# The second halves of the prefix tiles and of the FFN output weights, subtracted on DVE instead of on GpSimd

### What is the reference?

```python
mod = (c_act @ w_ada + b_ada)                       # six vectors: sh1, sc1, gt1, sh2, sc2, gt2
h = rms_norm(x, g_mix) * (1.0 + sc1) + sh1
proj = h @ w_in                                     # cv, cg, q, k, v, og, a_low
u = causal_depthwise_conv(cv * sigmoid(cg), conv_w, conv_b)      # 31 taps, 512 channels
y_conv = silu(layer_norm(u, ln_g, ln_b))
log_a = log_sigmoid(a_low @ w_a2 + b_a2) / GATE_TAU
o = gla_chunked(q, k, v, log_a)                     # gated linear attention: a state runs over all earlier rows
y_gla = rms_norm(o, gla_norm_g) * silu(og)
x = x + gt1 * (concat(y_conv, y_gla) @ w_out)
h = rms_norm(x, g_ffn) * (1.0 + sc2) + sh2
x = x + gt2 * ((silu(gate) * up) @ w_ffn_out)       # gate, up = split(h @ w_ffn_in), 2816 wide
y = rms_norm(x, g_final) * (1.0 + scf) + shf
```

### What does the change do?

`BY_POOL` loses the 28 prefix tiles (`EARLIER`) and the 22 tiles `dn`; GpSimd keeps `FIRST[1:]`, `og2`, `og3`, every second tile of `WOUT`, `ga0` and `up0`. On GpSimd the calls for the moved tiles go. On DVE new calls of `second_part` appear: `xt{i+1}` in turn `i`, ahead of `e_ka`; `xn{i}` behind `e_dec` (in turn 13 ahead of `og0`); `dn0` ahead of `ffn_input(0)`. The calls for `dn1` to `dn21` (L1306, between `af` and `act_lo`) and for `xt0` (L1085) stand in DVE's program already and did nothing as long as the names were in `BY_POOL`.

```diff
@@ -84,7 +84,7 @@
 PLACE = {name: n for n, name in enumerate(STREAM)}
 RELEASED = {name: n + 1 for n, name in enumerate(USED)}
 
-BY_POOL = set(FIRST[1:] + EARLIER + GATES[2:] + WOUT[1::2] + ["ga0", "up0"] + [n for n in FFN if n[:2] == "dn"])
+BY_POOL = set(FIRST[1:] + GATES[2:] + WOUT[1::2] + ["ga0", "up0"])
 
 
 
@@ -535,7 +535,7 @@
             for n in range(AHEAD):
                 second_part(STREAM[n])
             for n, name in enumerate(FIRST):
-                if STREAM[n + AHEAD] in FIRST + ["xt0"]:
+                if STREAM[n + AHEAD] in FIRST:
                     second_part(STREAM[n + AHEAD])
                 if n == 3:
                     m0_p.wait(pool, f"sh1-{KD // 2 - 1}")
@@ -551,8 +551,6 @@
                     if j >= 2:
                         pool.wait_ge(ep_r, j)
                     pool.tensor_tensor(la_lo[:, j % 2], e_la[:, j % 2], la_hi[:, j % 2].bitcast(F32), ALU.subtract).then_inc(ep_gl, 1)
-                if i + 1 < PT:
-                    second_part(f"xt{i + 1}")
                 if i == 1:
 
                     gl_p.wait(pool, "diag1")
@@ -566,8 +564,6 @@
                     if j:
                         pool.wait_ge(es_p, j)
                     pool.tensor_tensor(e_ksum[:], e_ksum[:], e_dec[:, j % 2], ALU.add).then_inc(es_p, 1)
-                if i < PT:
-                    second_part(f"xn{i}")
                 if i >= PT - 1:
                     second_part(f"og{i - PT + 1}")
             for name in GATES[CT - 1:] + WOUT + FFN[:2]:
@@ -576,8 +572,6 @@
             for k in range(1, KD, 2):
                 h2_a.wait(pool, f"hi{k}")
                 h2_p.done(pool.tensor_tensor(h2_lo[:, k], h2t[:, k % 4], h2_hi[:, k].bitcast(F32), ALU.subtract), f"lo{k}")
-            for f in range(FT):
-                second_part(f"dn{f}")
             row_v.wait(pool, "gf")
             for n, h in QUARTER[:-1]:
                 x2_v.wait(pool, f"x{n}{h}")
@@ -1175,6 +1169,8 @@
                     earlier_gate(j)
                 if i > 1:
                     some_convolution(1)
+                if i + 1 < PT:
+                    second_part(f"xt{i + 1}")
                 if i < PT:
                     e_sq.wait(dve, "rstd", i)
                     through(dve, f"xt{i}")
@@ -1189,6 +1185,8 @@
                     own_picks(0, len(LEVELS))
                     earlier_gate(0)
                     own_diagonal()
+                if i == PT - 1:
+                    second_part(f"xn{i}")
                 if i in (PT - 1, PT):
                     second_part(f"og{i - PT + 1}")
                 else:
@@ -1198,6 +1196,8 @@
                     dve.wait_ge(ev_ka, j + 1)
                     dve.scalar_tensor_tensor(e_dec[:, j % 2], e_ka[:, j % 2, RANK:KA], valid[:, j:j + 1], e_dec[:, j % 2],
                                              ALU.mult, ALU.mult).then_inc(ev_k, 1)
+                if i < PT - 1:
+                    second_part(f"xn{i}")
                 for m, k in BESIDE_TILE.get(i, []):
                     vector_step(m, k)
                 if i in CONV_TILES:
@@ -1281,6 +1281,7 @@
                 h2_v.done(dve.tensor_scalar(h2t[:, k % 4], bank[1 + k // 2][:, k % 2 * OWN:(k % 2 + 1) * OWN],
                                             mods["gain2"][:, k:k + 1], mods["m_sh2"][:, k:k + 1], ALU.mult, ALU.add), f"t{k}")
 
+            second_part("dn0")
             ffn_input(0)
             ffn_input(1)
             for k in range(KD):
```

### Where does the old version spend its time?

One profiled execution on the slowest core, in us unless ns is written; L12 is line 12 of the kernel. 1 busy time (PEld: TensorE's weight loads), 2 busy tenths in 40 slices (PEclk: granted clock), 3 DMA queues, 4 the chain that ended last, 5 costly groups with the idle time before them and its releaser, 6 DMA issues.

```text
span 566.4 us, 9731 instructions; the slowest of 8 cores (557.8 to 566.4 us)
## 1 busy us (share of the span) xinstructions
PE 476.8 (84%) x2962; PEld 430.1 (76%) x2962; DVE 455.9 (80%) x538; ACT 273.9 (48%) x471; POOL 234.8 (41%) x125
## 2 busy tenths in 40 slices
PE   1727989957688988887798899889999999999991
PEld 0426989856577977776697777779999999999991
DVE  1787999976999799999969537677877886897567
ACT  1244684542455456545544663554444444435423
POOL 0156757603566465664543134243223223223223
PEclk9999998986786687878767879989999999999996
DMA  8999757174345546344232285168967995986501
GB/s 224 312 312 349 258 186 224 45 231 164 129 146 163 165 149 193 115 147 150 74 113 76 75 273 215 70 195 277 316 224 251 297 303 192 293 294 200 173 0 74
DMA packets 30147, 108.31 MB, mean 191 GB/s; under 512 B 3457, under 2 KB 4114, under 8 KB 29842
## 3 DMA queue, kind: packets, MB, share of 16 engines
q1 hardware_dynamic: 29106, 104.04, 56.7%
q10 hardware_dynamic: 992, 3.67, 2.0%
HBM read 106.64 MB, written 1.05 MB: 190 GB/s over the span
## 4 chain that ended last, share of the span: by engine, by line
PE 54%; DVE 17%; issue 12%; DMA 7%; ACT 5%; SPq 1%; DVEq 1%; POOLq 0%; ACTq 0%
PE bank L1715 21%; PE bank L1364 7%; PE bank L1366 7%; PE bank L1365 7%; DVE conv L1144 6%; DMA ada<-ada 4%; PE bank L1540 4%; DMA ada_sb<-ada 2%; DMA raw<-win 2%; PE bank L1515 1%; PE bank L1627 1%; DVE pacc L1068 1%; PE bank L1450 1%; DVE e_lo L1210 1%; DVE ql L1014 1%
## 5 line engine op out<-in xcount | busy, mean ns | idle before, releaser
L524 POOL TENSOR_TENSOR lo<-raw,hi 128x1024 fp32r<-128x1024 f32 x74 | 188.5, 2552 | 216.9 <-ACT hi L594 197.8
L594 ACT ACTIVATE hi<-raw 128x1024 fp32r<-128x1024 f32 x123 | 126.7, 1049 | 48.5 <-PE bank L1366 47.1
L1144 DVE SCALAR_TENSOR_TENSOR conv<-u,vecs_sb,conv 128x256 f32<-128x256 f32 x120 | 103.7, 913 | 0.0
L1715 PE MATMUL bank<-h_hi,hi 128*128 128x256 f32 x352 | 99.2, 282 | 3.1 <-DVE lo L903 2.5
L1715 PE MATMUL bank<-h_hi,lo 128*128 128x256 f32 x352 | 98.7, 280 | 0.0
L1715 PE MATMUL bank<-h_lo,hi 128*128 128x256 f32 x352 | 98.6, 280 | 0.0
L1308 DVE TENSOR_TENSOR act_lo<-af,act_hi 128x256 fp32r<-128x256 f32 x22 | 47.0, 2137 | 38.9 <-ACT act_hi L890 38.9
L1715 PEld LDWEIGHTS bank<-h_hi,hi 128*128 128x128 f32 x352 | 66.9, 190 | 4.8 <-issue 3.8
L903 DVE TENSOR_TENSOR lo<-raw,hi 128x1024 fp32r<-128x1024 f32 x49 | 62.6, 1311 | 8.4 <-ACT hi L594 8.4
L1715 PEld LDWEIGHTS bank<-h_lo,hi 128*128 128x128 f32 x352 | 67.3, 191 | 0.9
L1715 PEld LDWEIGHTS bank<-h_hi,lo 128*128 128x128 f32 x352 | 66.8, 190 | 0.0
(11 more groups left out here) (232 smaller groups left out, 1065.2 us busy)
## 6 DMA issues: line engine op xcount, KB each, us to landing
ada_sb<-ada SPq DMA_DIRECT2D x48, 512.0 KB, 5.2
raw<-wfi SPq DMA_DIRECT2D x44, 512.0 KB, 5.4
raw<-wfo SPq DMA_DIRECT2D x22, 512.0 KB, 5.6
raw<-win SPq DMA_DIRECT2D x21, 512.0 KB, 5.5
ada<-ada SPq DMA_DIRECT2D x16, 512.0 KB, 7.7
raw<-xt SPq DMA_DIRECT2D x14, 512.0 KB, 4.2
raw<-xn SPq DMA_DIRECT2D x14, 512.0 KB, 3.9
raw<-wout SPq DMA_DIRECT2D x8, 512.0 KB, 3.9
```

Source lines behind the costliest of these rows:

```text
L524: pool.tensor_tensor(lo[:, n % SPLIT], raw[:, n % RAW], hi[:, n % SPLIT].bitcast(F32), ALU.subtract).then_inc(split_lo_p, 1)
L594: act.activation(hi[:, n % SPLIT], raw[:, n % RAW], ACT.Copy).then_inc(split_hi, 1)
L1144: ins = dve.scalar_tensor_tensor(conv[:, j], u[:, j, k:k + OWN], tap, conv[:, j], ALU.mult, ALU.add)
L1715: ins = pe.matmul(bank[f % 3][:, o:o + OWN], w_part[:, s, c], h_part[:, k], start=o == k == n == 0, stop=k == KD - 1 and n == 2, skip_grou ...
```

### What were the times without the change?

| | |
|---|---|
| median of 3 runs (lowest, highest) | 563.66 us (563.23, 564.31) |
| span of the profiled execution, core 4, the slowest | 566.4 us |
| spans of the 8 cores in it | 557.8 to 566.4 us |
| busy: TensorE, DVE, ScalarE, GpSimd | 476.8, 455.9, 273.9, 234.8 us |
| GpSimd's subtractions of tiles (L524), 74 | 188.5 us, 2552 ns each |
| DVE's subtractions of tiles (L903), 49 | 62.6 us, 1311 ns each |
| DVE's convolution steps (L1144), 120 | 103.7 us, 913 ns each |

### What was expected?

DVE, stalled by GpSimd's instructions, was taken to bound the prefix loop, TensorE the FFN. 16.4 + 2.0 - 1.1 + 1.0 + 1.6 = 19.9 us less gave a median of 543.8 us, range 536 to 553.

### Did it help?

Run time went down by 4.6%.

The changed kernel takes 537.18 us (median of three executions; 536.36 to 540.42) against 563.47 us (563.23 to 564.31) for the kernel before on the same chip: a ratio of 0.954, 95% interval 0.9506 to 0.9575. The gain is 26.3 us; the forecast was 543.8 us, 19.9 less, in a range of 536 to 553, so the time lies near the lower end of the range. The profiled execution of the kernel after took 537.18 us, and its slowest core, core 0, spans 535.6 us.

A forecast was written before the change was run, and what follows sets the result against it.

The forecast's parts named there:

- What bounds the loop, and why: Prefix loop: DVE sets the 11.22 us turn; 4.98 us of it is convolution steps standing still under GpSimd's instructions.
- Five steps at 3 us or less: Sign of being right: the prefix loop's five convolution steps take 3 us or less in DVE's timeline, before 7.04.
- Regular turns: Nine of prefix turns 2 to 12: 4.17 us stall removed, 2.35 paid for splits, 1.82 net a turn, 16.4 in all.
- rival C: Prefix loop: `la_lo` and `e_ksum` hold up nothing, until TensorE's 9.25 us a turn stops it; 539.0 us, chance 0.12.
- The new waits: Prefix loop: DVE's splits wait on ScalarE's first halves; `xn` level at 218.5 against 218.7, 0.1 a turn, 1.1 us charged.
- Turns with the column sum: Two prefix turns with the extra column sum of `sc2`, TensorE already late: 1.0 us less a turn, 2.0 together.
- TensorE as the next bound: Prefix loop: TensorE busy 9.25 us a turn at clock 0.78, just under the new period of 9.40.
- Rival B: Prefix loop: TensorE bounds the turn at 10.26 us, at a clock of 0.71; 550.5 us, chance 0.22.
- Start of the loop: `xt0` and first prefix turns: stalls removed against splits DVE gains; 1.0 us less, bounds 3 less to 2 more.
- The entry: FFN entry: `dn0` on DVE costs 1.18 us, `ga1`, `up1` come 2.0 earlier; net 0.8 less, 1.6 with the clock.
- The clock's part: FFN entry: without TensorE's lower level behind its wait, up to 1.6 us more gained; half taken, 0.8.
- A: The forecast itself: DVE's prefix turn shrinks to about 9.4 us; 543.8 us, stated bounds 538 to 548, chance 0.58.

### Why was the prediction right, and where it missed?

**What bounds the loop, and why.** Right, and shown: the hold by GpSimd's splits, by idle subtractions that bring it back and by memsets that don't. Five steps at 3 us or less were asked for; they took 2.60.

**Regular turns: 1.82 us, less 0.1 for new waits.** Right in mechanism; 2.17 measured in turns 6 to 12, while turns 2 and 3, close to the start, gave 1.2 and 1.9 on core 0. Two pieces of the term were mis-sized. I kept the hold of `la_lo` (0.31) as in the earlier trace rows; it fell behind DVE's own split of `xt`, and DVE pays nothing, so that the five steps lost 7.04 - 2.60 = 4.44 us where 4.17 were forecast. And the pair of splits costs 2.27 from start to start, where I took the 2.35 of the row. 4.44 - 2.27 = 2.17. The step of the argument that failed is "keeps `la_lo` and `e_ksum`" at their old price: the first half of rival C came true, the second (`e_ksum` costs nothing) did not.

**The new waits.** Right on the point: 218.5 against 218.7 was called level. In the regular turns DVE does not wait for `xn`'s half, so the 1.1 us charged were not paid, and the run with `e_ksum` on DVE shows how little was missing (0.34 us a turn).

**Turns with the column sum: 2.0 us.** About right in the mean, but by luck, as the clock that decides it is not in the term. On core 0 the two turns take 22.7 us after and 22.5 before, so nothing is won there. Over the eight cores they take 18.8 to 22.7 after and 22.4 to 24.0 before, 2.6 us less on average. After, their length goes with TensorE's granted clock in them: 18.8 us at 1.00 (core 3), 19.6 at 0.91 (cores 2, 4 and 6), 21.1 at 0.84 (1 and 7), 22.7 at 0.77 (0 and 5). Cores 0 and 5 are also the two slowest of that profile. DVE waits there for the column sum on TensorE (timelines of DVE after, on core 0 and on core 3):

```profile
183.31 0.76 DVE L1059 TENSOR_SCALAR pacc<-ada_sb,cact 128x1024 f32<-128x1024 f32 x1 [4.20 <-PE bank L1380]
179.58 0.75 DVE L1059 TENSOR_SCALAR pacc<-ada_sb,cact 128x1024 f32<-128x1024 f32 x1 [1.14 <-PE bank L1380]
```

What makes the clock differ between the cores in these turns, no run shows.

**Turns 13 and 14.** The step left out. The sum stopped at turn 12, though turn 13 also loses a split of GpSimd's and turn 14 stands on TensorE. Timelines of turn 14 (a TensorE matmul, then DVE's `e_dec`), on core 4 before and on core 0 after:

```profile
290.03 0.41 PE L1364 MATMUL bank<-h_hi,hi 128*128 128x256 f32 x1
...
295.19 0.48 DVE L1199 SCALAR_TENSOR_TENSOR e_dec<-e_ka,valid_sb,e_dec 128x256 f32<-128x256 f32 x1 [2.67 <-ACT e_dec L790]
```

```profile
265.98 0.28 PE L1365 MATMUL bank<-h_hi,hi 128*128 128x256 f32 x1
...
269.76 0.48 DVE L1197 SCALAR_TENSOR_TENSOR e_dec<-e_ka,valid_sb,e_dec 128x256 f32<-128x256 f32 x1
```

Before, TensorE came into the last turns at the lower level (granted 0.50 from 283 to 290 us on core 4 and from 280 to 285 on core 0; 0.41 us a matmul) and DVE waited 2.67 us for what hangs on it (2.06 on core 0); after, its clock is 1.00 and the wait is gone. With turn 13's split this is 3.3 us on core 0.

**TensorE as the next bound.** Rival B's 10.26 us a turn did not come: it needed a clock of 0.71, and the regular turns run at 1.00. The prediction's step "I take 0.78" was the cautious side, and the rule that TensorE's 9.25 us would stop rival C was wrong for the same reason.

**Start of the loop and FFN.** Start: -1.8 against -1.0, inside its bounds. The entry behaved as told: `h2t` 1.2 us later behind the diagonal, TensorE's wait 0.45 in place of 2.46, net -1.2 on core 0 against -0.8. The clock's part was taken by half (0.8) and came in full: from 343 to 353 us, across the first step, it is 1.00 in the profile after. What that is worth, the cores of the profile before tell. Cores 1, 3 and 5 had 1.00 in the first 4 us from the first product with `ga1` and took 192.0 to 192.4 us from there to the end; the other five had 0.57 to 0.68 and took 193.5 to 194.4. The kernel after takes 192.2 on core 0. The FFN's steps are worth nothing, as forecast: TensorE is busy 163.00 of 163.00 us from 352 to 515.

The rule of the Trainium skill that spoke against the change (Perfetto Trace Analysis, section Optimizing Scalar/DVE Operations: a saturated DVE may hand work to GpSimd, with the shared port as its reservation) was weighed rightly: here the reservation is worth the 26.3 us.

Three figures around the forecast do not follow from its own terms. With every term at its bound A reaches from 538.1 to 554.8, not to 548; C with 3 us at the start comes to 537.0, not 536; and B with the two bounds against it to 555.1, not 553.

In all, the mechanism held, and the sum of 19.9 us fell 6.4 short of the 26.3. What was missing is turns 13 and 14, which the sum left out (3.3 us on core 0), the hold of `la_lo`, the new waits that did not come, and the clock. These went all the same way; on core 0 the turns of the column sum took back 2.2 us. The time came out nearest to rival C's 539.0, but with only part of C's mechanism: `e_ksum` still costs 0.54 us a turn, TensorE's 9.25 us stopped nothing, and the column-sum turns won in full on core 3 alone.

### What carries over to other kernels?

Where DVE's rows are several times as long as the same shape elsewhere, lay GpSimd's timeline beside them before calling DVE saturated: an instruction that reads tiles on GpSimd is paid for on DVE at GpSimd's length (2.16 us net for a split of 128 x 1024 here, against 1.14 for doing it on DVE). Move such work to DVE where DVE sets the pace, and stop where DVE waits for others, since the gain is given back there. And carry the sum to the end of the stage: the first and last turns of a loop, and the engine that follows at another clock, are part of it. Before saying what a term gave, read it on every core: the two column-sum turns gave nothing on core 0 and 3.85 us on core 3.

### What was not expected of the hardware?

- The hold goes both ways: GpSimd's `la_lo` takes 1.75 us instead of 0.73 when DVE's split was first.
- It is not only operations on two tiles that are held: eight `sh_bc`, each of one tile and a scalar, took 5.93 us under two splits of GpSimd and 1.66 without.
- The granted clock in the loop differs between runs that differ little. With turns of 9.05 us it is 1.00 on all cores; with 9.32 us and a DVE wait of 0.34 it is 0.91 to 0.97; with the wait removed, at 9.16 us, it is 1.00 again; yet at 10.17 us (half of the prefix tiles) it is also 1.00, again on all cores, with TensorE less busy (47.2 of 60 us against 51.7). What exactly it follows stays open.
- With `e_ksum` moved to DVE behind the split, the loop lost its last hold and the kernel became about 1% slower, since DVE then reached a wait that the hold had covered.
